# Border loads reordered, and rows and attention outputs turned by DMA in a hybrid decoder block

### What does this kernel compute?

```
h   = rmsnorm(x, norm_mix)                       # x: 16 x 2048 x 1024
proj = h @ w_in                                  # 1024 x 6424, split into:
  rq, rk (512 each), rv, rg (1024 each)          # retention, 4 heads
  nq (512), three key/value pairs (128 each), ngate (24)   # sparse attention
  ga, gb (1024 each)                             # the two merge gates
y_a = retention(rq, rk, rv, rg) @ w_ret_o        # chunks of 128, group norm, silu gate
y_b = nsa(nq, ...) @ w_nsa_o                     # compressed + top-8 selected + window
x   = x + (sigmoid(ga) * y_a + sigmoid(gb) * y_b) @ w_out
h   = rmsnorm(x, norm_ffn)
a, b = split(h @ w_up)                           # 2 x 2816
x   = x + (gelu(causal_conv3(a)) * b) @ w_down
out = rmsnorm(x, norm_final)
```

### What does the change do?

- Pass A, tiles 2 to 15: the rows are turned by `dma_start_transpose` from `xn` into `hTs` (label `turn` in place of `tr`). The two turns of the next tile come ahead of the four `ya` and four `ga` groups, and its first readers behind them.
- Pass B: `otr` and `otrev` are gone; SyncE issues `oturn`, a DMA transpose of `nso` into `noT`, and `no` waits for it. The scheduler knows it as 2.5 us on a lane `LAND`.
- Start: `gmix` and `ident` are loaded behind the first row tile; stores of the first two `hTs`, the loads of the next four row tiles and the small constants are issued behind the last group that waits for the first weights.
- A to B: the space of `wga` and `wro` (WG, WO) is kept, and the pass B weights `wgb` and `wout` are loaded into it while pass A ends. Zeroing of keys and queries moves from DVE to POOL, window keys and selected keys have semaphores of their own, and four gate pieces of tile 0 are put in the first prologue.
- B to F: the convolution constants `cw`, `cb` are loaded in pass A; four feed-forward weight tiles are loaded in pass B when the last `gb` has been computed; the early norm of pass F's first tile follows the last pair, not the middle one; in pass F the row loads 0 and 1 and `gfin` come behind `wdn`.
- At the start of each pass ACT runs one tiny activation of the function that the pass uses.

```diff
         def project(t):
-            out = [("tr", t, 0), ("tr", t, 1)]
+            how = "tr" if t < 2 else "turn"
+            out = [(how, t, 0), (how, t, 1)]
             out += [("q", t, 0), ("k", t, 0), ("q", t, 1), ("k", t, 1)]
             out += [("v", t, 0, 0), ("v", t, 0, 1), ("zt", t, 0), ("g", t, 0, 0), ("g", t, 0, 1)]
...
-            if t >= 1:
+            if t >= 2:
                 fill += [("rot", t - 1, 1)]
             fill += [("val", t, 0), ("val", t, 1)]
+            if t == 1:
+                fill += [("rot", t - 1, 1)]
             if new:
...
-            fill += ya[0:1] + new[0:1] + ya[1:3] + new[1:2] + ya[3:4] + [("ga", t, 0)] + new[2:] + [("ga", t, 1)]
-            fill += [("rot", t, 0), ("ga", t, 2), ("ga", t, 3)]
+            if t == 0 or not new:
+                fill += ya + [("ga", t, 0), ("ga", t, 1), ("rot", t, 0), ("ga", t, 2), ("ga", t, 3)]
+            else:
+                fill += new[0:2] + ya + [("ga", t, cc) for cc in range(4)] + new[2:12] + [("rot", t, 0)] + new[12:]
...
             def h_ready(t):
-                pe.wait_ge(s_ta, tr_act[ti[("tr", t, 1)]])
-
-            pe.wait_ge(s_const, 32)
+                if t < 2:
+                    pe.wait_ge(s_ta, tr_act[ti[("tr", t, 1)]])
+                else:
+                    pe.wait_ge(s_turn[t % 2], 32 * (t // 2))
...
+            act.wait_ge(s_warm, 1)
+            eng.activation(out=self.warm[:], in_=self.warm[:], func=AF.Square)
...
                         dve.wait_ge(s_tr, ti[("tr", (k - 2) // 2, k % 2)])
+                    elif k >= 6:
+                        dve.wait_ge(s_turn[(t - 1) % 2], 32 * ((t - 1) // 2))
...
+            load_x(0)
+            eng.dma_start(out=gmix[:], in_=self.g_mix_row).then_inc(s_gm, 16)
+            eng.dma_start(out=ident[:], in_=self.ident_d).then_inc(s_const, 16)
+            for k in (1, 2, 3):
+                load_x(k)
+            eng.dma_start(out=xi[:], in_=self.cd["c_xi"]).then_inc(s_xi, 16)
+            for dst, src in ((zeta, self.cd["c_zeta"]), (dmt, self.cd["c_dmt"]), (gng, self.gng)):
                 eng.dma_start(out=dst[:], in_=src).then_inc(s_con2, 16)
-            sp.wait_ge(s_one, 1)
...
+                if kind == "turn":
+                    sub = lab[2]
+                    sp.wait_ge(s_xn, 2 * t + sub + 1)
+                    sp.wait_ge(s_gen, gi[("ga", t - 2, 3)])
+                    sp.wait_ge(s_h[b], 16 * (t // 2))
+                    eng.dma_start_transpose(out=hTs[b][:, :, sub * 128:(sub + 1) * 128], in_=xn[sub][:]).then_inc(s_turn[b], 16)
+                elif kind == "q" and lab[2] == 1 and t >= 2:
...
+                elif lab == ("g", 1, 1, 1):
+                    sp.wait_ge(s_xn, 4)
+                    sp.wait_ge(s_gen, gi[lab])
+                    for k in range(4, 8):
+                        load_x(k)
+                    for t2 in range(2):
+                        eng.dma_start(out=self.hT_scr[:, :, t2 * TT:(t2 + 1) * TT], in_=hTs[t2][:]).then_inc(s_h[t2], 16)
...
+                    if t == NTL - 1:
+                        eng.dma_start(out=self.WO[:], in_=self.wout_scr).then_inc(self.s_wo, 16)
+                elif lab == ("ga", NTL - 1, 3):
+                    sp.wait_ge(s_gen, gi[lab])
+                    eng.dma_start(out=self.WG[:], in_=self.wgb_scr).then_inc(self.s_wg, 16)
...
+                    others.append((("oturn", n, sub), "SP", 0.5, [("nso", n, sub)]))
+                    others.append((("oturned", n, sub), "LAND", 2.5, [("oturn", n, sub)]))
...
-                e += group(("otr", n, sub), 1, 0.22, [("nso", n, sub)], "DVE", ("otrev", n, sub), 0.69)
...
+        early, late = prologue(1), epilogue(0)
+        run([], prologue(0) + early[0:1] + [late[0][0:4]], [])
...
-                half = self.pairs[n][len(self.pairs[n]) // 2]
+                tail = self.pairs[n][-1]
+                waiting.append((("ldg", n), "SP", 0.0, [("gb", n, 6, 1)]))
                 waiting.append((("pld", n), "SP", 0.0, [("gb", n - 1, 6, 1), ("q", n, 1, 1)]))
                 for i in range(2):
-                    waiting.append((("psq", n, i), "ACT", 1.25, [("A",) + half, ("pld", n)]))
+                    waiting.append((("psq", n, i), "ACT", 1.25, [("A",) + tail, ("pld", n)]))
...
-                    pe.wait_ge(s_gd, gd[("otrev", n, 0)])
-                    pe.wait_ge(s_gd, gd[("otrev", n, 1)])
+                    for sub in range(2):
+                        pe.wait_ge(s_oturn[sub], 16 * (n + 1))
...
+            for s in (1, 0):
+                pool.settle(eng.memset(KWT[s][0][64:96, :], 0.0))
+                eng.memset(KWT[s][1][0:64, :], 0.0).then_inc(s_kz[s], 1)
+                pool.wait_ge(s_kz[s], 1)
+                if s == 1:
+                    pool.settle(eng.memset(QTs[1][0][64:96, :, :], 0.0))
+                    eng.memset(QTs[1][1][0:64, :, :], 0.0).then_inc(s_zero[1], 1)
+                    pool.wait_ge(s_zero[1], 1)
+                eng.memset(KST[s][1][32:64, :], 0.0).then_inc(s_kz[s], 1)
+                pool.wait_ge(s_kz[s], 2)
...
+                elif kind == "oturn":
+                    sub = lab[2]
+                    sp.wait_ge(s_nso, nsi[("nso", n, sub)])
+                    if n >= 1:
+                        sp.wait_ge(s_gen, ge[("no", n - 1, 6)])
+                    eng.dma_start_transpose(out=noT[:, :, sub * 128:(sub + 1) * 128], in_=nso[:, sub, :]).then_inc(s_oturn[sub], 16)
+                elif kind == "ldg":
+                    sp.wait_ge(s_gen, ge[("gb", n, 6)])
+                    for f in range(16, 20):
                         eng.dma_start(out=self.wups[f], in_=self.wup_scr[f]).then_inc(self.s_wf[f], 16)
...
+            for fc in (14, 15, 20, 21):
+                eng.dma_start(out=wups[fc], in_=self.wup_scr[fc]).then_inc(self.s_wf[fc], 16)
+            load_rows(2)
+            load_rows(3)
             eng.dma_start(out=gff[:], in_=self.g_ffn_row).then_inc(s_g, 16)
-            for dst, src in ((cw, self.convw), (cb, self.convb), (gfin, self.g_fin)):
-                eng.dma_start(out=dst[:], in_=src).then_inc(s_c, 16)
-            for fc in range(14, NFC):
-                eng.dma_start(out=wups[fc], in_=self.wup_scr[fc]).then_inc(self.s_wf[fc], 16)
             wd = self.wdn_scr.rearrange("(p f) n -> p f n", p=128)
+            sp.wait_ge(self.s_pturn, 32)
             for i in range(6):
                 f1 = min(NFC, 4 * i + 4)
                 eng.dma_start(out=wdn[:, 4 * i:f1, :], in_=wd[:, 4 * i:f1, :]).then_inc(s_wd[i], 16)
+            load_rows(0)
+            load_rows(1)
```

More of the change, by code:

```diff
@@ L191, in build @@
             self.VCO = [[self.sb(f"VCO{s}{g}", [128, 97], BF16) for g in range(2)] for s in range(NSEQ)]
-            self.w2s = [self.sb(f"w2_{k}", [128, 2, 64], BF16) for k in range(2)]
-            self.cb1 = [self.sb(f"cb1_{k}", [128, 2], F32) for k in range(2)]
             self.AR = self.sb("AR", [128, 24576], BF16)
+            self.WG, self.WO = self.sb("WG", [128, 8192], BF16), self.sb("WO", [128, 8192], BF16)
+            self.cw, self.cb = self.sb("cw", [128, NFC * 3], F32), self.sb("cb", [128, NFC], F32)
+            self.s_wg, self.s_wo = self.sem("wg"), self.sem("wo")
             self.X = [self.sb(f"X{i}", [128, D], F32) for i in range(2)]
@@ L222, in build @@
                 self.wups += [self.AR[:, i * 2048:(i + 1) * 2048] for i in range(4)]
+                self.wups += [self.WG[:, i * 2048:(i + 1) * 2048] for i in range(4)]
+                self.wups += [self.WO[:, i * 2048:(i + 1) * 2048] for i in (2, 3)]
                 with contextlib.ExitStack() as st2, nc.psum_tensor("bank7", [128, 512], F32) as self.bank7:
@@ L227, in build @@
                     self.st = st2
-                    self.alloc_x(3, self.X[0:1])
+                    self.alloc_x(3, self.X[0:1] + [self.WO[:, i * 2048:(i + 1) * 2048].bitcast(F32) for i in range(2)])
                     self.pass_f()
@@ L310, in pass_a @@
         SG = self.SG
-        w2 = self.w2s
+        w2 = [self.sb(f"w2_{k}", [128, 2, 64], BF16) for k in range(2)]
+        self.cb1 = [self.sb(f"cb1_{k}", [128, 2], F32) for k in range(2)]
         b1 = [self.sb(f"b1_{k}", [128, 2], F32) for k in range(2)]
@@ L385, in pass_a @@
         s_sq, s_rs, s_xn = self.sem("r_sq"), self.sem("r_rs"), self.sem("r_xn")
+        s_turn = [self.sem(f"r_turn{i}") for i in range(2)]
         s_tr, s_ta, s_td = self.sem("r_tr"), self.sem("r_ta"), self.sem("r_td")
@@ L650, in dve_body @@
                 bank = gen[(gi[lab] - 1) % 3] if lab in gi else None
-                if lab == ("xn", 4, 0):
-                    dve.wait_ge(s_c2, 64)
+                if lab == ("xn", 6, 0):
+                    dve.wait_ge(s_c2, 96)
                     for k in range(2):
@@ L671, in dve_body @@
                     c = lab[2]
+                    dve.wait_ge(s_con2, 48)
                     dve.wait_ge(s_tr, ti[lab])
@@ L798, in sp_body, with load_x @@
             sp = Lane(eng)
[L799 to L804, removed]
```

(123 more changed lines are left out.)

65 lines of the change are left out of this document (28 added, 37 removed).

### What did one profiled run look like?

How to read it: one execution, slowest core, us unless ns; L and a number is a source line. 1 busy time by engine, 2 the same in 40 slices (tenths; PEclk the granted TensorE clock), 3 DMA queues, 4 the chain that set the end, 5 groups by cost and what they waited for, 6 DMA issues and landing times. The chain is left out here.

```text
span 2498.2 us, 60806 instructions; the slowest of 8 cores (2487.0 to 2498.2 us)
## 1 busy us (share of the span) xinstructions
PE 2382.1 (95%) x20992; PEld 1751.3 (70%) x20992; DVE 1411.6 (57%) x3173; ACT 1326.9 (53%) x3148; POOL 362.7 (15%) x532
## 2 busy tenths in 40 slices
PE   6799999999998799999999997899999999999998
PEld 4577878778777466666667665577777777777776
DVE  2445545445454666676666663556666666655555
ACT  3445445445453667777777763444444544444444
POOL 1111112111011122222223231000000000000000
PEclk9899999999999899999999998899999999999999
DMA  9864665637327523323222225611112111111110
GB/s 180 141 117 82 109 111 92 103 89 117 90 54 173 164 61 92 96 88 95 61 81 66 70 77 165 199 43 43 44 53 67 44 43 44 50 45 43 43 44 35
DMA packets 189787, 213.38 MB, mean 85 GB/s; under 512 B 113904, under 2 KB 159088, under 8 KB 185488
## 3 DMA queue, kind: packets, MB, share of 16 engines
q1 hardware_dynamic: 185808, 171.63, 24.0%
q0 software_dynamic: 3680, 37.87, 11.2%
HBM read 182.28 MB, written 82.35 MB: 106 GB/s over the span
## 5 line engine op out<-in xcount | busy, mean ns | idle before, releaser
L1359 ACT ACTIVATE s_pe<-psf 128x512 bf16<-128x512 f32 x824 | 441.6, 605 | 161.2 <-PE psf L1277 104.6
L1735 PE MATMUL psf<-s_wdn,s_uT 128*128 128x512 bf16 x1408 | 306.5, 379 | 0.0
L1735 PEld LDWEIGHTS psf<-s_wdn,s_uT 128*128 128x128 bf16 x1408 | 137.8, 98 | 162.7
L1757 ACT COPY psf<-s_halo 128x2 f32<-128x2 f32 x308 | 50.7, 165 | 373.9 <-PE psf L1723 371.7
L445 PE MATMUL psf<-s_AR,s_hTA 128*128 128x512 bf16 x1024 | 233.4, 379 | 0.4 <-DMA s_AR<-w_in 0.4
L1803 DVE SCALAR_TENSOR_TENSOR s_t<-psf,s_cw,s_t 128x256 f32<-128x256 f32 x352 | 169.7, 482 | 103.9 <-ACT s_t L1760 100.0
L1767 ACT ACTIVATE s_ge<-s_t,s_cb 128x256 f32<-128x256 f32 x352 | 179.3, 509 | 57.2 <-DVE s_t L1804 55.6
L1804 DVE SCALAR_TENSOR_TENSOR s_t<-psf,s_cw,s_t 128x256 f32<-128x256 f32 x352 | 170.3, 484 | 40.0 <-DVE s_t L1803 4.1
L1292 PEld LDWEIGHTS bank<-s_VS,s_pe 128*128 128x128 bf16 x2176 | 127.5, 98 | 67.3 <-issue 6.0
L445 PEld LDWEIGHTS psf<-s_AR,s_hTA 128*128 128x128 bf16 x1024 | 99.4, 98 | 105.0 <-issue 0.8
L1760 ACT ACTIVATE s_t<-psf,s_cw 128x256 f32<-128x256 f32 x352 | 169.6, 482 | 0.6
(11 more groups left out here) (213 smaller groups left out, 4739.8 us busy)
## 6 DMA issues: line engine op xcount, KB each, us to landing
s_xt<-x SPq DMA_DIRECT2D x48, 512.0 KB, 4.3
x_scr<-s_xt SPq DMA_DIRECT2D x32, 512.0 KB, 4.0
out<-s_osb SPq DMA_DIRECT2D x32, 512.0 KB, 2.9
s_xt<-x_scr SPq DMA_DIRECT2D x24, 512.0 KB, 5.6
wup_scr<-w_up POOLq DMA_DIRECT2D x16, 704.0 KB, 13.1
s_X<-x SPq DMA_DIRECT2D x16, 512.0 KB, 6.3
hT_scr<-s_hTA SPq DMA_DIRECT2D x16, 512.0 KB, 14.2
ma_scr<-s_maT SPq DMA_DIRECT2D x16, 512.0 KB, 11.6
```

The costliest lines, as they stand in the source:

```text
L1359: eng.activation(out=pe_[(p - 1) % 7][:], in_=scb[(p - 1) % 3][:, :], func=AF.Exp, scale=0.125).then_inc(s_exp, 1)
L1735: ins = eng.matmul(pd[:, :], lhsT=uT[:, fc, sub * 128:(sub + 1) * 128], rhs=wdn[:, fc, half * 512:(half + 1) * 512], start=(fc == 0), stop ...
```

### How fast was the old version?

| stretch of the span, us | what runs | PE busy, us | length, us |
|---|---|---|---|
| 0 to 125 | start of pass A | 90.1 | 125 |
| 125 to 725 | pass A | 599.6 | 600 |
| 725 to 875 | end of A, start of B | 125.3 | 150 |
| 875 to 1475 | pass B | 580.7 | 600 |
| 1475 to 1600 | end of B, start of F | 95.9 | 125 |
| 1600 to 2475 | pass F | 875.0 | 875 |
| 2475 to 2500 | end of F | 15.6 | 25 |

### What was expected?

The prediction took TensorE to bound the kernel nearly everywhere, with time lost only at the borders. Gains of 60 us less 6 us of waits left 54 us off, giving 2446 us, range 2424 to 2476 us.

### Faster or slower?

Slower: a run takes 3.5% more time than it did.

The changed kernel takes 1.0346 times the time before (95% interval 1.0294 to 1.0399): 2584.53 and 2593.63 us against a median of 2499.86 us.

A forecast was written before the change was run, and what follows sets the result against it.

The forecast's parts named there:

- the wait for the turns: Pass A: small TensorE waits for row turns, 6 us lost in all, given 3.1 us landing and 15 us of cover.
- The way to the other side: Pass A: turns wait in the crowded queue, 5 us more per tile plus slow clock, 70 us, about 2516 us; slower 0.05.
- the third step: Pass A: taking 28 blocks of 8 row transposes off TensorE gains 17 us, nearly whole.
- the borders: Starts of passes A and F, A to B, and the early norm: less TensorE idling, gains of 5, 15, 8 and 5 us.
- the attention turns of pass B: Pass B: 128 turns of attention outputs cost TensorE 11.6 us; 10 counted as gain because ScalarE paces part.
- 15 us at the start of pass F: Start of pass F: convolution constants loaded earlier remove TensorE idling and the slow clock behind it, 15 us gained.
- 5 at the end of pass B: At 1500 to 1525 us: TensorE idles 7.8 us as the early norm holds up ScalarE; 5 us gained.
- 8 from A to B: From A to B: 12.3 us idle in 25; less zeroing on VectorE and gate pieces as filler gain 8 us.
- 5 at the start: Start of pass A, limited by the weight stream: moving about 3 MB behind it gains 5 us.

### Why was the prediction wrong?

The forecast was 2446 us, faster by 54; measured were 2584.53 and 2593.63 us, slower by 3.5%.

**The main cause.** In pass A the DMA turns of the rows were issued while GpSimd's DRAM-to-DRAM weight casts filled the 16 DMA engines in bursts. SyncE then needed up to 18.0 us to issue one turn, and up to 8.2 us for a plain store ahead of one. On the slowest core TensorE stood 75.7 us in 11 waits; with the slow clock behind them pass A grew from 802.1 to 885.2 us. With nothing changed but the casts issued behind each tile's turns, the longest issue was 2.7 us, the slowest core had no wait for turned rows left, and pass A took 795.7 us. With SyncE's own stores and row loads moved behind the turns, and the casts left, pass A took 903.4 us. So it is the casts that delay the turns. The stores just ahead of the turns do not do it by themselves: with the casts out of the way they stood in the same place and did no harm. The Trainium skill, in "DMA: Bandwidth & Descriptors", section "Issuing engines are not separate DMA queues", states that transfers of SyncE, ScalarE and GpSimd run on the same 16 DMA engines and interleave; the trace agrees, as between 125 and 690 us the key store landed in 12.6 us in the changed kernel and in 2.5 us with the casts behind the turns.

**The step that failed: the wait for the turns, put at 6 us in all.** It measured 75.7 us. It was set from 15 us of cover (eight groups of 16 matmuls) against a landing of 3.1 us, and the time that SyncE takes to issue was put at nothing. The landing of 3.1 us was measured in pass F, where the DMA share is 0.15; in pass A, where it was 0.54 before the change, the turns landed in 5.1 us in the median, and a pair of them took up to 20.39 us to issue. And the cover counts from the place of the turn in the list, while SyncE issued it later: in that tile TensorE came to the reader 11 us after the first issue began, and in two others before it began. The row that warned of it was read and then set aside: the key store, right ahead of the turn, took 17.7 us to land. The way to the other side named in the forecast (late turns and a slow clock behind them, 70 us more of waiting, 2516 us) is what happened, and its size is nearly that of the 75.7 us. All ways to a slower kernel together had been given a chance of 0.05. What it still missed, about 70 us up to 2584, lies mostly in the next step: 52 us there, 16 in the row turns, about the 17 us of the third step, and 2 in the borders.

**The second step that failed: the attention turns of pass B, put at 10 us gained.** They lost 42. With the row turns undone, the kernel took 1.0045 times the time before, and with the attention turns undone as well, 0.9875; pass B went from 783.5 to 740.0 us. The turn itself is quick there (2.4 to 6.0 us to landing). It was late because SyncE works its list in order and stood ahead of it at other things: the loads of x, each of which waits until a store has landed, and in the last tile two early turns of pass F and weight loads. At the last tile this was 9.1 us from the finished copy to the issue, and a wait of 14.4 us. With only these moved behind the attention turns, the waits fell from 37.1 to 3.1 us and pass B took 745.9 us. Even so the DMA turn gains nothing over TensorE (738.8 to 745.9 us on the eight cores, against 738.4 to 741.1), though it saves 11.6 us of matmuls.

**The third: 17 us for the transposes taken off TensorE in pass A.** The forecast had it that work taken from a full TensorE comes off nearly whole. With the turns undisturbed pass A took 795.6 us in the mean of the eight cores, against 796.6 us with TensorE turning the rows: about 1 us, not 17. Part is seen: on the slowest core waits of 8.3 us for the masked scores (`inT`) between 125 and 796 us, which are below 0.5 us in that stretch in the older order. The rest was not traced.

**What was right: the borders.** Forecast were 15 us at the start of pass F, 5 at the end of pass B, 8 from A to B and 5 at the start: 33. With both turns undone the time is 31 us below before (0.9875 of 2500). On the slowest cores pass A is 3.8 us shorter, pass B 12.6 (752.6 to 740.0) and pass F 16.7 (943.5 to 926.8). In the kernel before, ScalarE waited 30.1 us at the start of pass F for the last of three constants issued behind row loads, and TensorE 12.0 us behind it; neither wait is left.

Taken back one after the other, the parts add up: 31 us gained at the borders, 42 lost by the attention turns, 75 lost by the row turns: 86 us slower. The 75 us hold for the row turns on top of the rest. Put alone into the kernel before, they cost 39 us in a single run, and why it is less there stays open.

### What carries over to other kernels?

Before work moves from a full engine to the DMA, look at how long the neighbouring transfers take to land in that very stretch; a landing time from a quiet stretch does not carry over. The mean DMA share can mislead: it was 0.54 in pass A before the change, while the bursts inside it were full. Then look at the queue that will issue it, since every wait ahead of the new transfer in that queue's list is part of its latency. Bulk transfers that nobody waits for, like casts made for a later pass, belong behind the urgent ones. And ask whether the move gains anything when nothing disturbs it: here neither turn did. The fastest kernel measured keeps both turns on TensorE and only the new borders (2466.61 and 2472.1 us). The kernel with both repairs together, casts behind and attention turns first, was not run.

### What did the runs show that was not expected?

- The issue of a transfer on SyncE is not of fixed length. A DMA transpose took 1.2 us where the engines are quiet, up to 18.0 us in the changed kernel and 24.6 us with the stores behind. A plain store of 256 KB took 0.5 us in one tile and 8.2 us in another. Even with both turns on TensorE, one store took 19.5 us to issue at 73 us, where GpSimd's weight loads were under way and the DMA share from 75 to 95 us was 1.00. All that SyncE has to issue behind it waits as well.
- With SyncE's stores behind the turns and the casts left, the median issue was quick (1.55 us), but the turns landed late instead (median 17.2 us, longest 34.5): the delay moved, it did not go away.
- After a stop of 11.67 us the granted clock stood at 0.50, and the 32 matmuls behind it took 5.01 us, against 3.66 us for the same 32 with the casts behind the turns.
- The cores of one execution drift apart where turns meet the casts. Their spans differ by up to 44.7 us in the changed kernel, 46.5 us with the stores behind and 36.8 us with the row turns alone, against 11.2 us before and 7.1 us with both turns on TensorE.
